# Norm rows and gain kept in idle columns of hT, the third pair's fills spread over 22 steps, gates wrapped round the first key and query projections

## What was changed

- The fills of pair 3 in jobs 0 and 1 follow the plan of the other pairs (16 steps, then the last four halves over seven). In every pair the fills of steps 1, 7, 13 and 19 move to the step after.
- Normalised rows and the gain lie in block 0 of hT's planes, which jobs 0 and 1 do not use; only the later tiles of the last job keep the old place, and the gain is loaded for the first and the last job only, in pieces of 64 columns. The normalisation of a tile becomes two operations on VectorE of 512 columns each. The x tiles of the next job no longer wait for the rotary scatters.
- Key and query weights of two pairs share one weight buffer, in its two halves, and are loaded together.
- Order of the dense part: gates 0 to 7, the keys and queries of pair 0, gates 8 to 15.
- The wait for the accumulator bank is per head, the far weighted matmuls run head by head, and in pair 3 the accumulators rotate over three banks (four in the last job).
- In the conv projection stage VectorE moves the transposed rows out one unit earlier.

```diff
-    outer = (7,) if job == 1 else (0, 7)
+    outer = (7,) if job == 1 else (7, 0)
...
     for n in range(NSTEP):
-        if hp == 2 and job + 1 < NJOB:
-            upto = min(total, -(-(n + 1) * total // 13))
-        elif n < FILL_STEPS:
+        if n < FILL_STEPS:
             upto = -(-(n + 1) * (total - late) // FILL_STEPS)
         else:
             upto = min(total, total - late + -(-(n + 1 - FILL_STEPS) * late // 7))
         plan.append(list(range(done, upto)))
         done = upto
+    for n in range(1, NSTEP, 6):
+        plan[n], plan[n + 1] = [], plan[n] + plan[n + 1]
...
+def weight_place(w):
+
+    return {1: (1, 0), 2: (0, 0), 4: (0, 0), 5: (1, 0), 6: (0, 0), 7: (0, 256), 8: (1, 0), 9: (1, 256), 10: (0, 0), 11: (1, 0)}[w]
+
+
+def weight_signal(w):
+
+    return {7: "ld_w2", 9: "ld_w3"}.get(w, "ld_w%d" % weight_place(w)[0])
+
+
+def dense_items(job):
+
+    gates = [("g", n) for n in range(16)]
+    return gates[0:8] + [("kq", c) for c in range(len(kq_chunks(job)))] + gates[8:16]
...
-        hb = [area(18400 + 512 * i, 1024, BF16) for i in range(2)]
-        gpre = area(19424, 1024)
+        hb_last = [area(18400 + 512 * i, 1024, BF16).rearrange("p (k n) -> p k n", k=8) for i in range(2)]
+        gpre_last = area(19424, 1024).rearrange("p (b n) -> p b n", n=64)
+        hb_hT = [hT[:, 4 + 2 * i:6 + 2 * i, :, 0:128].rearrange("p k r n -> p (k r) n") for i in range(2)]
+        gpre_hT = hT[:, 0:4, :, 0:128].bitcast(F32).rearrange("p k r n -> p (k r) n")
...
+        def rows_home(job, n):
+
+            last = job == NJOB - 1 and n >= len(first_tiles(job))
+            return (hb_last[n % 2], gpre_last) if last else (hb_hT[n % 2], gpre_hT)
...
-        def acc_bank(gb, h):
-            return 4 + h
+        def acc_bank(job, gb, h):
+            if gb < 12:
+                return 4 + h
+            return 4 + (2 * gb + h) % (4 if job + 1 == NJOB else 3)
+
+        def bank_before(job, gb, h):
+
+            for before in range(2 * gb + h - 1, -1, -1):
+                if acc_bank(job, before // 2, before % 2) == acc_bank(job, gb, h):
+                    return divmod(before, 2)
+            return None
...
-                e.dma_start(out=gpre, in_=gpred[:, :]).then_inc(sem["ld_gpre"], 16)
-                m.put("ld_gpre", job, 16)
+                to = gpre_last if job == NJOB - 1 else gpre_hT
+                for t in range(2):
+                    e.dma_start(out=to[:, 8 * t:8 * t + 8], in_=gpred.rearrange("p (k t n) -> p t k n", t=2, n=64)[:, t]).then_inc(sem["ld_gpre"], 16)
+                m.put("ld_gpre", job, 32)
...
                         e.wait_ge(sem["pe_score"], m.at("pe_score", (job, 3 * NSTEP - 1)))
-                        for bt in range(3):
-                            e.wait_ge(sem["rp_out%d" % bt], m.at("rp_out%d" % bt, (job, 3)))
-                        load_x(job + 1, tiles[0], 0)
-                        load_gain(job + 1)
-                        for i in range(1, 3):
+                        for i in range(2):
                             load_x(job + 1, tiles[i], i)
+                    if tiles and N == FIRST_STEP + 1:
+                        load_x(job + 1, tiles[2], 2)
...
+                        if job + 1 == NJOB - 1:
+                            load_gain(job + 1)
...
                 load_w(job, 6)
+                load_w(job, 7)
                 e.wait_ge(sem["pe_proj"], m.at("pe_proj", ("g", job, 15)))
-                load_w(job, 7)
-                e.wait_ge(sem["pe_proj"], m.at("pe_proj", ("kq", job, 0, len(kq_chunks(job)) - 1)))
                 e.wait_ge(sem["pe_pv"], m.at("pe_pv", (job, 0, 5, 1)))
                 load_w(job, 8)
-                for hp in range(3):
-                    e.wait_ge(sem["pe_proj"], m.at("pe_proj", ("kq", job, hp + 1, len(kq_chunks(job)) - 1)))
-                    e.wait_ge(sem["pe_pv"], m.at("pe_pv", (job, hp + 1, 5, 1)))
-                    load_w(job, 9 + hp)
+                load_w(job, 9)
+                for hp in (1, 3):
+                    e.wait_ge(sem["pe_proj"], m.at("pe_proj", ("kq", job, hp, len(kq_chunks(job)) - 1)))
+                    e.wait_ge(sem["pe_pv"], m.at("pe_pv", (job, hp, 5, 1)))
+                    load_w(job, 10 + hp // 2)
...
+            def item_copied(job, i):
+                kind, n = dense_items(job)[i]
+                if kind == "g":
+                    e.wait_ge(sem["act_proj"], m.at("act_proj", ("g", job, n)))
+                else:
+                    kq_copied(e, job, 0, n)
...
-            def far_weighted(key, rp, r, half, p, out):
-
-                def rest(a, start):
-                    c0, rows = 192 * (a // 2) + 128, slice(64 * (a % 2), 64 * (a % 2) + 64)
-                    v = VF[rp][:, 1 - half, a] if a % 2 == half else VX[rp][:, a // 2]
-                    for h in range(2):
+            def bank_free(job, gb, h):
+
+                if gb >= 12 and acc_bank(job, gb, h) >= 6:
+                    kq_copied(e, job, 3, len(kq_chunks(job)) - 2)
+                    kq_copied(e, job, 3, len(kq_chunks(job)) - 1)
+                before = bank_before(job, gb, h)
+                if before is not None:
+                    e.wait_ge(sem["dve_num"], m.at("dve_num", (job,) + before))
+                    e.wait_ge(sem["act_inv"], m.at("act_inv", ("ln", job) + before))
+
+            def far_weighted(job, gb, key, rp, r, half, p, out):
+
+                first, last = (0, 1) if r == 0 else (1, 0)
+
+                def rest(h, which, start):
+                    for a in (which, which + 2):
+                        c0, rows = 192 * (a // 2) + 128, slice(64 * (a % 2), 64 * (a % 2) + 64)
+                        v = VF[rp][:, 1 - half, a] if a % 2 == half else VX[rp][:, a // 2]
                         ins = e.matmul(out[h][:, r, a, :], lhsT=v[rows, 192 * r + 64 * h:192 * r + 64 * h + 128], rhs=p[rows, h, c0:c0 + 64],
-                                       start=start, stop=False, skip_group_check=True)
+                                       start=(start and a == which), stop=False, skip_group_check=True)
                     return ins
 
-                first, last = (0, 1) if r == 0 else (1, 0)
-                rest(first, r == 0)
-                rest(first + 2, False).then_inc(sem["pe_rest"], 1)
-                m.put("pe_rest", key)
-                for a in range(4):
-                    c0 = 192 * (a // 2) + 64 * (a % 2)
-                    for h in range(2):
+                def whole(h):
+                    for a in range(4):
+                        c0 = 192 * (a // 2) + 64 * (a % 2)
                         e.matmul(out[h][:, r, a, :], lhsT=VF[rp][:, half, a, 192 * r + 64 * h:192 * r + 64 * h + 128],
                                  rhs=p[:, h, c0:c0 + 64], start=False, stop=False, skip_group_check=True)
-                e.wait_ge(sem["pe_rest"], m.at("pe_rest", key))
-                rest(last, False)
-                return rest(last + 2, False)
+
+                for h in range(2):
+                    if r == 0:
+                        bank_free(job, gb, h)
+                    rest(h, first, r == 0).then_inc(sem["pe_rest"], 1)
+                    m.put("pe_rest", key + (h,))
+                    if h == 0:
+                        whole(0)
+                e.wait_ge(sem["pe_rest"], m.at("pe_rest", key + (0,)))
+                rest(0, last, False)
+                whole(1)
+                e.wait_ge(sem["pe_rest"], m.at("pe_rest", key + (1,)))
+                return rest(1, last, False)
...
-                project_gates(job)
-                nkq = len(kq_chunks(job))
-                for c in range(nkq):
-                    if c < 4:
-                        e.wait_ge(sem["act_proj"], m.at("act_proj", ("g", job, 12 + c)))
+                items = dense_items(job)
+                for i, (kind, n) in enumerate(items):
+                    if i >= 4:
+                        item_copied(job, i - 4)
                     else:
-                        kq_copied(e, job, 0, c - 4)
-                    project_kq(job, 0, c, 4 + c % 4, 0, 8)
+                        e.wait_ge(sem["dve_c2"], m.at("dve_c2", ("cat", job, 3, i)))
+                    if kind == "g":
+                        project_gate(job, n, 4 + i % 4)
+                    else:
+                        project_kq(job, 0, n, 4 + i % 4, 0, 8)
                 e.wait_ge(sem["act_v"], m.at("act_v", (job, nv - 1)))
-                for c in range(nkq - 4, nkq):
-                    kq_copied(e, job, 0, c)
+                for i in range(len(items) - 4, len(items)):
+                    item_copied(job, i)
...
-                e.activation(out=hb[s], in_=x_tile(job, n), func=AF.Square, accum_out=ss[s]).then_inc(sem["act_norm"], 1)
+                e.activation(out=rows_home(job, n)[0], in_=x_tile(job, n).rearrange("p (k n) -> p k n", k=8), func=AF.Square, accum_out=ss[s]).then_inc(sem["act_norm"], 1)
...
-                if n == 0:
```

(65 more changed lines are left out.)

## The computation

```python
def rms_norm(x, g):
    y = xf * lax.rsqrt(jnp.mean(xf * xf, axis=-1, keepdims=True) + NORM_EPS)
    return (y * g).astype(x.dtype)

def encoder_layer(x, ...):
    h = rms_norm(x, norm_pre)
    z = h @ w_in                      # 1024 x 3584
    q, k, v, g_attn, c_a, c_b, g_conv = jnp.split(z, ...)
    q, k = rope_partial(q), rope_partial(k)          # first 16 of 64 columns of a head
    # three centred dilated windows (128,1), (512,4), (2048,16), joined by their softmax sums
    attn = dilated_mixture_attention(q, k, v) * jax.nn.silu(g_attn)
    conv = conformer_conv(c_a, c_b, ...) * jax.nn.silu(g_conv)
    y = jnp.concatenate([attn, conv], axis=-1) @ w_out
    return x + rms_norm(y, norm_post)
```

## Where the time went without the edit

| What | Value |
|---|---|
| Time, median of 3 runs | 1654.94 us (1653.77 to 1663.68) |
| The profiled execution's own time | 1655.43 us |
| Its span, slowest core (4) | 1653.9 us |
| Spans of the eight cores | 1628.6 to 1653.9 us |
| TensorE matmuls busy | 1398.6 us (85%) |
| VectorE busy | 969.3 us (59%) |
| ScalarE busy | 876.6 us (53%) |
| Mean granted TensorE clock, core 4 | 0.932 |
| Chain that ended last | PE 58%, DVE 14%, DMA 9%, issue 8%, ACT 7% |

### Its profile

One profiled execution on the slowest core, in us unless ns is written; L12 is line 12 of the kernel. 1 busy time (PEld: TensorE's weight loads), 2 busy tenths in 40 slices (PEclk: granted clock), 3 DMA queues, 4 the chain that ended last, 5 costly groups with the idle time before them and its releaser, 6 DMA issues.

```text
span 1653.9 us, 32678 instructions; the slowest of 8 cores (1628.6 to 1653.9 us)
## 1 busy us (share of the span) xinstructions
PE 1398.6 (85%) x11760; PEld 735.9 (44%) x11760; DVE 969.3 (59%) x1325; ACT 876.6 (53%) x1390; POOL 101.8 (6%) x133
## 2 busy tenths in 40 slices
PE   1589989899977987997978867878999998999788
PEld 0244434355555433442445555333443343555543
DVE  3577352167776867636157668776765202666756
ACT  3464452267677535254247668545645332667654
POOL 0100131000000010013000000010001200000000
PEclk9999999999967998997989967999999999999889
DMA  6831823445476884181535466867343262255447
GB/s 167 147 108 48 149 71 73 105 94 134 108 185 182 258 218 100 27 147 39 131 53 143 113 169 185 255 190 182 107 95 79 73 153 41 65 124 132 105 138 265
DMA packets 208285, 213.23 MB, mean 129 GB/s; under 512 B 91904, under 2 KB 182016, under 8 KB 207360
## 3 DMA queue, kind: packets, MB, share of 16 engines
q1 hardware_dynamic: 169344, 171.51, 35.7%
q0 software_dynamic: 37488, 34.91, 14.7%
q10 hardware_dynamic: 1296, 4.72, 0.8%
HBM read 188.22 MB, written 42.99 MB: 140 GB/s over the span
## 4 chain that ended last, share of the span: by engine, by line
PE 58%; DVE 14%; DMA 9%; issue 8%; ACT 7%; SPq 2%; POOL 1%; DVEq 0%; ACTq 0%; POOLq 0%
PE psall L697 27%; PE psall L732 6%; PE psall L717 5%; DMA s_AR<-xw 4%; PE psall L771 3%; PE psall L756 3%; PE psall L914 2%; DMA s_AR<-s_AR 2%; PE psall L691 2%; PE psall L880 2%; DMA y<-s_AR 2%; DVE s_AR L1476 2%; DVE s_CH L1423 1%; PE psall L891 1%; PE psall L845 1%
## 5 line engine op out<-in xcount | busy, mean ns | idle before, releaser
L697 PE MATMUL psall<-s_hT,s_wblk 128*128 128x512 bf16 (+1 forms) x2192 | 491.4, 374 | 14.0 <-DVE s_CH L1381 11.1
L1211 ACT ACTIVATE s_AR<-psall 128x1024 bf16<-128x1024 f32 (+1 forms) x288 | 272.3, 953 | 137.2 <-PE psall L815 67.4
L697 PEld LDWEIGHTS psall<-s_hT,s_wblk 128*128 128x128 bf16 x2192 | 195.1, 99 | 239.1 <-issue 31.7
L1439 DVE TENSOR_TENSOR s_AR<-s_AR,s_cb 128x1024 bf16<-128x1024 bf16 (+1 forms) x288 | 182.4, 644 | 88.6 <-ACT s_AR L1211 86.9
L1243 DVE SCALAR_TENSOR_TENSOR s_AR<-s_AR,s_small 128x1024 bf16<-128x1024 f32 x76 | 96.0, 1282 | 104.6 <-ACT s_small L1070 60.8
L691 PE MATMUL psall<-s_cb,s_AR 128*128 128x128 bf16 x608 | 56.8, 255 | 95.0 <-DVE s_AR L1243 68.6
L771 PE MATMUL psall<-s_wblk,s_hT 128*128 128x512 bf16 x512 | 122.2, 389 | 0.0
L1322 DVE CAST s_AR<-psall 128x512 bf16<-128x512 f32 x48 | 33.1, 690 | 139.7 <-PE psall L697 138.9
L717 PE MATMUL psall<-s_wblk,s_catA 128*128 128x512 bf16 x384 | 101.1, 387 | 8.7 <-DVE s_AR L1476 8.6
L717 PE MATMUL psall<-s_wblk,s_CH 128*128 128x512 bf16 x384 | 100.3, 384 | 0.0
L880 PE MATMUL psall<-s_AR 64*128 64x64 bf16 x768 | 59.5, 202 | 47.8 <-ACT s_AR L1125 27.3
(11 more groups left out here) (113 smaller groups left out, 2118.7 us busy)
## 6 DMA issues: line engine op xcount, KB each, us to landing
s_AR<-xw SPq DMA_DIRECT2D x115, 512.0 KB, 5.2
y<-s_AR SPq DMA_DIRECT2D x48, 512.0 KB, 3.9
s_AR<-vscr SPq DMA_DIRECT2D x60, 384.0 KB, 4.8
vscr<-s_AR SPq DMA_DIRECT2D x80, 192.0 KB, 2.3
s_AR<-vscr SPq DMA_DIRECT2D x24, 480.0 KB, 6.4
s_AR<-s_AR SPq DMA_DIRECT2D x192, 32.5 KB, 1.9
s_catA<-wpw POOLq DMA_DIRECT2D x12, 512.0 KB, 11.1
s_wblk<-wkq POOLq DMA_DIRECT2D x12, 512.0 KB, 6.6
```

The costliest lines, as they stand in the source:

```text
L697: ins = e.matmul(ps, lhsT=w[:, kc, c0:c0 + 128], rhs=cols(kc), start=(kc == 0), stop=(kc == 7))
L1211: e.activation(out=P[N % 3][:, 0:2 * w].rearrange("p (h n) -> p h n", h=2), in_=PSALL[:, b0:b0 + 1024].rearrange("p (h n) -> p h n", h=2)[ ...
L1439: e.tensor_tensor(out=pt, in0=pt, in1=mask.unsqueeze(1).to_broadcast([128, n, w]), op=ALU.mult).then_inc(sem["dve_mask"], 1)
```

## Timing with the edit

The kernel now needs 1.1% less time.

The changed kernel takes 1640.19 us (median of 6, 1636.07 to 1644.33) against 1659.6 us for the kernel before in the same comparison. Some executions here had one die at a lower clock; the ratios leave them out, medians may hold them, so ratios are what is compared. The ratio is 0.989, interval 0.9857 to 0.9923: about 18 us faster, where 43 us were forecast.

What follows compares the result with a forecast made beforehand. TensorE was taken to bound the dense part and most attention steps, with the rotary round trip or accumulator banks where it pauses. The terms 21 + 7 + 9 + 15 - 9 = 43 us gave 1612 us, range 1593 to 1636.

Steps and rivals of the forecast that it cites:

- the gates behind the first key and query projections: Handoff to attention: eight gates hide the rotary round trip, all but about 1 us; about 7 us per job, 21 us.
- the 9 us set against them: Costs: two half operations per tile on VectorE, gain load in small pieces, transfers colliding in pair 3 of jobs 0 and 1.
- The spread of the fills: Pair 2, jobs 0 and 1: spread like pair 1, job 0 gains 7 us; job 1, with its rotary gather, 9 us.
- a collision there: Pair 3, jobs 0 and 1: x tiles, 2 MB output weights, value loads and late scatter collide before step 84; within 9 us.
- the way to a slower kernel: Jobs 0 and 1: late scatter and value loads queue behind x tiles, norm halves stretch pair 3; near 1665 us; slower 0.04.
- the block boundaries: Attention: per-head wait, a moved fill and rotating banks take about half the 12.2 and 4.2 us waits; about 15 us, three jobs.

## Afterwards

### Why the gain came, and why it was 18 us and not 43

**Main cause of the gain: the gates behind the first key and query projections.** TensorE used to stand idle for 8.2, 7.3 and 8.2 us in the three jobs while the first pair's keys and queries went through a gather, VectorE's rotation and a scatter. Eight gate projections now run during that time and the gap is 0.9 to 1.2 us. From the last pointwise matmul to the first exp the three jobs became 7.4, 6.1 and 7.4 us shorter, 20.9 us in all; 21 us were forecast. With only this order put back, the kernel took 1663.28 us, 1.0015 times the kernel before (0.996 to 1.007), against 0.989 for the change. All the other parts together, what they won and what they cost, come to nothing that can be measured, and that is why 18 us came and not 43: one part gave nothing, and the costs were larger than the 9 us set against them.

**The spread of the fills: right where it acts, given back next door.** Forecast: 16 us from pair 2 of jobs 0 and 1. They became 7.9 and 12.5 us shorter. With the fills alone put back into 13 steps pair 2 lost 12.6 us of these 20.4, and pair 3 won 12.2 us; the ratio was 0.988 beside 0.989. So the spread itself was worth nothing in the end, and the other 7.8 us of pair 2 have another source, most likely the load of the output weights that left it (below). TensorE's granted clock took part in both: it was 0.855 and 0.840 over pair 2 with 13 steps against 0.992 and 0.989 with the spread, and 0.749 and 0.731 over pair 3 against 0.674 and 0.693. How many us of the two pairs are the clock's, no run isolates.

The late fills bring late rotary scatters, and SyncE issues its transfers in the order of its program. The third x tile of the next job, whose normalisation runs between the steps of pair 3, now stands behind these scatters and the value loads. It goes out 14.6 us after step 72 of job 0 (5.2 us with the fills in 13 steps, at once before the change), its norm starts at 23.6 us (15.9 and 15.5 us), and the exp of step 81 waits behind it. Loading that tile with the first two cut the one step from 8.4 to 3.8 us but pair 3 by 0.4 and 1.9 us only, as the fourth tile was then the late one; loading the 2 MB of output weights later left the step at 7.8 us. So it is the held-up queue, and not the weights. The prediction named a collision there, as part of a cost of 9 us and as the way to a slower kernel. This term was the second that missed: it was too small, as pair 3 of jobs 0 and 1 alone grew by 5.2 and 7.3 us.

Pair 3 of job 2 grew by 6.7 us in the median, by another pause: value loads beside the 2 MB of output weights. It is one that hits some cores and not others. Two of eight cores had it before the change, seven with it, three with the heads alternating, two with all gates first again, and none only when the 2 MB were issued six steps later. That points to the weights; each kernel was profiled in one execution, so it is no more than that. Why it hits more cores of the changed kernel is open.

**The step that failed: the block boundaries.** 15 us were expected from shorter waits for the accumulator banks: TensorE waited 12.2 and 4.2 us in job 0 for the logs and numerators of the previous block, and about half was to go. (Half of these 16.4 us in three jobs would be 24.6 us; where 15 comes from is not said.) The waits did shrink: idle time before the first far weighted matmuls fell from 47.8 to 17.1 us on core 4. But pair 0 of jobs 0 and 2 and pairs 1 and 2 of job 2, where little else was changed, moved by only -1.0 to +0.4 us. The prediction read only the waits and put the new order of the matmuls at nothing, without a reason. A far step multiplies some blocks of 64 rows and some of 128. Head by head, it goes from 64 to 128 rows and back twice, where it went once. On a switch the next matmul starts 122 to 126 ns after the one before it, against 29 ns between alike ones. The median far step, from its first matmul's start to its last one's, grew from 0.66 to 0.81 us; over the 96 far steps of a core that is an estimate of 15 us. The two groups of matmuls together, overlap counted once, were busy 90.3 us before and 106.8 us after. With the heads alternating again, the shorter waits and moved fills kept, they were busy 85.1 us and the ratio was 0.9821 (0.9766 to 0.9875): some 11 us less, by intervals that touch. Pairs 0 to 2 of the three jobs became 9.3 us shorter. Pairs 0 to 2 of job 2, where the fills of pair 3 were spread before already and no x tiles follow, were then 5.5 us shorter than before the change, against 1.2 us with the head-by-head order: that is about the size that was forecast for the waits of one job, and the order took most of it. The Trainium skill, in TensorEngine Tiling (Array Packing), section Key Properties, says that changing the tiling mode drains TensorE; by that rule, the trace agrees, with the 122 to 126 ns.

**A cost that the prediction missed: 2 MB of output weights moved from pair 2 to pair 1.** Pair 1 of jobs 0 and 1 became 2.5 and 5.1 us longer. In job 1 the load goes out at 882.34 us on core 1, amid the value loads of the pair's second half, which land 14.05 us after the last of them was issued; TensorE waits 5.2 us for them. Issued six steps later, the pause of 6.8 us went, and one of 9.3 us came. With the weights in pair 2, the heads alternating in both kernels compared, pair 1 was 6.2 and 5.9 us shorter and pair 2 5.3 and 6.2 us longer. In jobs 0 and 1 the weights cost 5 to 6 us wherever they are loaded (in job 2 the same move changed pairs 1 and 2 by 0.2 us at most), so part of what pair 2 won with the change was this load leaving it. That the load comes from GpSimd's queue and the values from SyncE's does not keep them apart: a value load of 480 KB took 14.1 us to land beside the weights, and 5.1 us before the change. The Trainium skill, in DMA: Bandwidth & Descriptors, section Issuing engines are not separate DMA queues, says that transfers started by either engine run on the same 16 DMA engines; the trace agrees, with the 14.1 us.

With the heads alternating, the third tile early and the weights in pair 2, the kernel took 1616.76 us, ratio 0.9731 (0.9676 to 0.9785). That it lies near the 1612 us forecast is luck as far as the forecast goes: this kernel has the old order of the heads and loads the tile and the weights elsewhere, so it is not the one that was forecast. The heads' order is the largest single part of the shortfall that a run isolates; the early tile alone gave 0.9856 (0.9809 to 0.9903), which its interval does not tell from 0.989, and the stages do not account for all that the three gave together.

Still open: why the output part of job 1 is 4.2 us longer, and why the pointwise part of job 2 ahead of the gates went from 52.6 to 56.7 us. Idle time before the far matmuls fell by 30.7 us on core 4 and their busy time rose by 16.5; where the rest went is not shown. No run isolates the two-part norm on VectorE or the gain load in small pieces.

### What to carry to other kernels

When a reordering removes a wait, count what the new order itself costs on the busy engine: here each switch between matmuls of unlike row counts cost some 95 ns more than a step between alike ones. Measure such a cost from start to start; the busy times of two interleaved groups must not be added up. When a stage gets shorter because work moves out of it, look at what now stands in the DMA queue ahead of the next stage's first load, and put the gain of both stages into one sum. Independent work placed behind the producer of a DMA round trip is the surest gain of the three, since it adds nothing.

### What the runs showed of the hardware that I had not expected

- A switch between matmuls of 64 and of 128 rows costs some 95 ns (122 to 126 ns from start to start against 29 ns). The mean duration of one, 200 to 206 ns, shows nothing of it. The sum of the two groups' busy times overstates it (27.8 us more, of which 16.5 us are left with the overlap counted once).
- A 2 MB load beside 1.5 MB of value loads takes their landing to 14.05 us from the last issue, from another engine's queue, and in jobs 0 and 1 a cost of 5 to 6 us follows the load from pair 1 to pair 2. One value load of 480 KB landed after 14.1 and 13.2 us in the two kernels with the load beside it, and after 5.1, 6.2 and 6.5 us in three without.
- The same matmuls get another clock by where they stand: the granted clock over pair 2 of jobs 0 and 1 was 0.851 and 0.826 with its fills in 13 steps and 0.992 and 0.989 with the fills spread. After the 11.8 us rotary transfer in job 1 of the kernel before (943 to 955 us, core 4) it was 0.51 over the next 15 us, about the lower of its two levels (1.2 GHz).
